# Dealing the most populated experts into shared pairs, and more identity products in TensorE's pauses

### What is the reference?

```python
def hierarchical_moe(h, w_group, b_group, w_router, b_router, w_gate, w_up, w_down):
    ...
    g_logits = (xt @ w_group).astype(jnp.float32) + b_group.astype(jnp.float32)
    ...
    _, g_idx = lax.top_k(g_logits, 1)
    ...
    top_v, top_i = lax.top_k(e_sel, TOP_K)
    top_w = jax.nn.softmax(top_v, axis=-1)
    ...
    for g in range(N_GROUPS):
        for e in range(EXPERTS_PER_GROUP):
            hid = jax.nn.silu(xt @ w_gate[g, e]) * (xt @ w_up[g, e])
            y = y + ((gate[:, g, e:e + 1].astype(hid.dtype) * hid) @ w_down[g, e]).astype(jnp.float32)
```

### Which lines change?

The table of places is filled in another way: behind places 0 to 7, ranks 8 to 23 go to four runs of four places, and ranks 24 to 31 to four pairs of neighbouring places, so that ranks 30 and 31 share a pair (places 14 and 15), and so do 28 and 29 (20 and 21), 26 and 27 (8 and 9), 24 and 25 (26 and 27). Before, ranks 31 and 30 were at places 14 and 22. The identity products ahead of the selection become 22 instead of 8, and those ahead of the last combination 34 instead of 20; the 4 in between stay.

```diff
-            ranks(0, 6, 1, [[1, 6]], 0)
-            for c in range(3):
-                ranks(7 + c, 31, 4, [[3, 6]], 6 + c)
-            for place, rank in ((6, 26), (10, 28), (14, 31), (18, 29), (22, 30), (26, 27), (30, 25), (31, 24)):
-                ranks(place, place + 1, 1, [[1, 1]], rank)
+            ranks(0, 8, 1, [[1, 8]], 0)
+            for place, rank in ((10, 8), (16, 12), (22, 16), (28, 20)):
+                ranks(place, place + 4, 1, [[1, 4]], rank)
+            for place, rank in ((8, 26), (14, 30), (20, 28), (26, 24)):
+                ranks(place, place + 2, 1, [[1, 2]], rank)
...
             pe.wait_ge(consts_ok, 1)
-            for i in range(8):
+            for i in range(22):
                 nc.tensor.matmul(PS[:, 0, 0:P], ident[:, :], ident[:, :], start=True, stop=True)
             pe.wait_ge(chosen_ok, 1)
...
-            for i in range(20):
+            for i in range(34):
                 nc.tensor.matmul(PS[:, 0, 0:P], ident[:, :], ident[:, :], start=True, stop=True)
```

### What does the profiler show before the change?

The page is one execution under the profiler, slowest core; times in us unless marked ns, Lnnn a source line. Parts: engine busy times, 40 slices in busy tenths (PEclk is TensorE's granted clock), DMA queues, the critical chain, the costliest instruction groups (busy, mean ns, idle before and its releaser), DMA issues.

```text
span 1006.1 us, 16045 instructions
## 1 busy us (share of the span) xinstructions
PE 955.9 (95%) x5172; PEld 598.3 (59%) x5173; DVE 439.3 (44%) x1137; ACT 271.2 (27%) x563; POOL 72.8 (7%) x117
## 2 busy tenths in 40 slices
PE   6989999899899998997999999999999999999995
PEld 6778887567688985786444444444444444444452
DVE  3963222666558336376343333332233322333327
ACT  3433222777541233112211111121111121111110
POOL 0100000400002000022010000000000000000001
PEclk9999999999999999998999999999999999999998
DMA  9743222203203211257299999999999998999936
GB/s 342 255 130 139 87 84 83 75 8 109 83 28 109 90 34 79 52 199 321 84 350 423 420 421 421 421 423 421 417 421 422 422 422 348 422 422 422 422 111 233
DMA packets 56336, 255.91 MB, mean 254 GB/s; under 512 B 9377, under 2 KB 11425, under 8 KB 31713
## 3 DMA queue, kind: packets, MB, share of 16 engines
q1 hardware_dynamic: 50464, 248.60, 62.0%
q0 software_dynamic: 2752, 4.20, 1.2%
q10 hardware_dynamic: 3072, 2.46, 0.8%
HBM read 248.89 MB, written 11.34 MB: 259 GB/s over the span
## 4 chain that ended last, share of the span: by engine, by line
PE 86%; DVE 7%; ACT 3%; issue 2%; DMA 1%; SPq 0%; DVEq 0%; ACTq 0%; POOLq 0%
PE PS L1846 23%; PE PS L1856 12%; PE PS L1456 9%; PE PS L1458 9%; PE PS L1457 9%; PE PS L1771 8%; PE PS L1563 2%; PE PS L1785 2%; PE PS L1579 2%; DVE w_lo L970 2%; PE PS L1897 2%; PE PS L1678 1%; PE PS L1446 1%; PE PS L1550 1%; PE PS L1848 1%
## 5 line engine op out<-in xcount | busy, mean ns | idle before, releaser
L1848 PE MATMUL PS<-units,Q 128*64 128x512 f32 x560 | 245.9, 592 | 0.0
L1846 PE MATMUL PS<-units,Q 128*64 128x512 f32 x400 | 175.9, 592 | 0.0
L1856 PE MATMUL PS<-units,Q 128*64 128x512 f32 x280 | 126.5, 596 | 5.9 <-DVE Q L1384 5.9
L1858 PE MATMUL PS<-units,Q 128*64 128x512 f32 x280 | 127.0, 598 | 0.0
L1846 PEld LDWEIGHTS PS<-units,Q 128*64 128x64 f32 x400 | 54.6, 137 | 105.8 <-issue 105.6
L1369 DVE TENSOR_TENSOR Q<-lnB,PS 64x256 f32<-64x256 f32 x70 | 26.8, 422 | 138.8 <-ACT lnB L879 138.7
L879 ACT ACTIVATE lnB<-PS 64x256 f32<-64x256 f32 x70 | 23.1, 382 | 217.5 <-PE PS L1848 217.5
L1856 PEld LDWEIGHTS PS<-units,Q 128*64 128x64 f32 x280 | 35.7, 136 | 68.6 <-issue 66.7
L1848 PEld LDWEIGHTS PS<-units,Q 128*64 128x64 f32 x560 | 76.5, 137 | 0.0
L1456 PE MATMUL PS<-aT_hi,w_hi 128*128 128x512 f32 (+1 forms) x200 | 71.4, 357 | 0.0
L1374 DVE COPY R<-PS 64x512 f32<-64x512 f32 x35 | 24.2, 693 | 107.5 <-PE PS L1858 107.5
(11 more groups left out here) (273 smaller groups left out, 1629.1 us busy)
## 6 DMA issues: line engine op xcount, KB each, us to landing
units<-in_w_up SPq DMA_DIRECT2D x64, 1024.0 KB, 15.8
units<-in_w_down SPq DMA_DIRECT2D x64, 1024.0 KB, 13.7
units<-in_w_gate SPq DMA_DIRECT2D x48, 1024.0 KB, 14.6
H<-in_w_gate SPq DMA_DIRECT2D x16, 1024.0 KB, 15.2
units<-in_w_in SPq DMA_DIRECT2D x4, 2048.0 KB, 8.4
units<-in_xkv SPq DMA_DIRECT2D x3, 2048.0 KB, 14.5
units<-in_w_out SPq DMA_DIRECT2D x2, 2048.0 KB, 7.9
units<-in_xq SPq DMA_DIRECT2D x2, 2048.0 KB, 8.5
```

What stands on the lines that cost most here:

```text
L1846: nc.tensor.matmul(PS[0:HALF, s, :], xgT(u)[:, k, slots], gate[:, k, :], start=(k == 0), stop=(k == KC - 1))
L1848: last = nc.tensor.matmul(PS[HALF:P, s, :], xgT(u)[:, k, slots], up_w(u)[:, k, :], start=(k == 0), stop=(k == KC - 1))
L1856: nc.tensor.matmul(PS[0:HALF, 5 + s, :], hidT(u)[:, k, slots], down_w(u)[:, k, 0:512], start=(k == 0), stop=(k == FC - 1))
L1858: last = nc.tensor.matmul(PS[HALF:P, 5 + s, :], hidT(u)[:, k, slots], down_w(u)[:, k, 512:1024], start=(k == 0), stop=(k == FC - 1))
```

### How fast was the old version?

| | |
|---|---|
| time, median of 3 runs (lowest to highest) | 1006.33 us (1005.96 to 1007.63) |
| time of the profiled execution, its span | 1007.86 us, 1006.1 us |
| TensorE busy, VectorE busy, ScalarE busy | 95%, 44%, 27% |
| stretch 500 to 940 us (expert loop): TensorE busy, DMA share, mean rate | 434.25 of 440 us, 1.00, 410 GB/s |
| most slices of the loop; the slice around 840 us | 421 to 423 GB/s; 348 GB/s |
| one weight load | 1024 KB (an expert has six) |
| granted clock 465 to 470, 470 to 475, 475 to 480 us | 0.70, 0.61, 1.00 |
| granted clock 980 to 985, 985 to 990, 990 to 995 us | 1.00, 0.66, 1.00 |

### What was expected?

The prediction took TensorE to set the time in the expert loop. Its terms, -5.2 - 1.6 - 0.6 + 1.0 = -6.4 us, gave 999.9 us, with a range of 997.5 to 1003.5 us.

### Faster or slower?

Change in run time: -0.18%.

The changed kernel takes 1004.91 us (median of 13 runs, 1003.74 to 1007.27) against 1006.5 us before (13 runs, 1005.9 to 1007.65): a ratio of 0.9982, interval 0.9975 to 0.999. That is 1.6 us faster, where 6.4 us were forecast. The profiled execution took 1005.19 us, its span is 1003.5 us.

A forecast was written before the change was run, and what follows sets the result against it.

The forecast's parts named there:

- the lag: Expert loop: weight transfers fall 8 to 10 us further behind over eight light turns, close to the slack.
- one preparation of second blocks less: Expert loop: one turn of 33.23 us becomes one of 28.07 us, 5.2 us saved, all on the path.
- waits for weights in the light turns behind: Expert loop, eight light turns after the last heavy pair: late weight transfers cost TensorE 1 us of waits.
- 14 more products ahead of the selection: Before the gather: products nearly fill TensorE's 3.96 us wait, so eight gather records avoid the lower clock; 1.6 us saved.
- 14 more products ahead of the combination: Kernel's end: VectorE's 0.94 us wait for half-clock products shrinks, 0.6 us saved.
- The strongest case for the other side: Expert loop: eight light turns outrun transfers by some 9 us, TensorE stalls, its clock falls, 1009 us; chance of slower 0.05.

### Why was the prediction wrong: the lag was seen, and its price was set too low?

The main cause: dealing the two fullest experts into one pair saves 5.2 us of TensorE's work, and 3.9 us of that comes back as waits for weights in the last two turns of the expert loop. The extra identity products change nothing measurable in the median: the kernel before with these products alone had a ratio of 0.9999 (0.999 to 1.0008). Together the kernel gains 1.6 us (1006.5 to 1004.9). Below, a heavy turn is one in which an expert has a second block of tokens, a light turn one without, and the lag is the time from a load's issue to its landing.

| step | forecast | measured |
|---|---|---|
| one preparation of second blocks less | -5.2 us | -5.2 us (loops of 489.11 and 483.89 us, both with half of the down weights) |
| waits for weights in the light turns behind | +1.0 us | +3.9 us (changed kernel's loop 487.78 us with full loads, 483.89 with lighter ones) |
| 14 more products ahead of the selection | -1.6 us | -0.2 us at most (20.96 us instead of 21.19 from the residual sum ahead of the routing to the first transposes) |
| 14 more products ahead of the combination | -0.6 us | 0.0 us (22.37 us instead of 22.32 from the last transposes to VectorE's statistics of the second tile; 23.06 with the products alone) |
| sum | -6.4 us | -1.5 us by the traces, -1.6 us by the times |

- The saved preparation was read rightly. A turn that also prepares a heavy pair took 33.2 us and one that prepares a light pair 28.1 us; one such turn is gone, and where the weights are not late the whole 5.2 us is gained.
- The waits for weights are the term that was mis-sized, and this is most of the miss. The mechanism was named: in a light turn TensorE needs 28.05 us and the transfers about 30, so each one adds to the lag, and only heavy turns let it shrink. (The transfers need some 30.5 us by an estimate from the trace: the 12.6 MB of weights leave out the result rows that go to DRAM, 1.28 MB in five light turns, and with them the 2.5 us of lag per turn come out.) But 1 us was allowed for a lag that was itself estimated to grow 8 to 10 us beyond the 19.3 us read. That came to 27 to 29 us; the largest lag without a wait is about 26 us, as 25.5 us cost none and 26.9 us did, and beyond that each microsecond of lag is one of TensorE's time. So 1 to 3 us of waits already followed from the forecast's own lag. The loads landed 26.9 us after their issue, and the last two turns took 60.06 us instead of 56.1. With the heavy pair three turns earlier, three more light turns followed, the waits came to 11.8 us in the last five turns instead of 4.0 in the last two, and the kernel took 1013.5 us, some 7 us more than before the change. With half of each down weight left out the waits were gone, and the change took 1000.3 us against 1006.6 for the kernel before with the same loads.
- What was overlooked is that the shared heavy turn wastes transfer time. A heavy expert is the time in which the loads catch up, and the room for loading ahead is one pair. Two heavy turns apart repay the lag twice. One double turn repays it once, and then the transfers stand still: 8.1 us of idle transfers by the rates of the slices, before 4.4 us. With the 5.2 us by which TensorE is shorter, the 3.7 us more make 8.9 us of extra lag, an estimate within the 8 to 10 us that were forecast: the lag was sized well, its price was not.
- The strongest case for the other side, that the light turns outrun the transfers, was thus what happened, at 3.9 us of waits instead of the 9 us that it named. The stalls were 1.6 us or less each, and the granted clock stayed at 1.00 (2.4 GHz) in every stretch from 900 to 966 us, so the fall of the clock forecast with them did not come.
- The products ahead of the selection were expected to keep the clock up, so that the gather would not begin at 1.2 GHz. They ran at the full rate and shortened the wait from 3.96 to 0.8 us (they took 3.1 us more, 5.18 instead of 2.05, where 3.6 us were forecast), and yet the first seven records of the gather were slow (0.63 us each behind the first, where a full-clock one has 0.40), before eight; between 470 and 475 us the mean granted clock was 0.77, before 0.61. Nor could the gather start earlier: it waits for rows that VectorE picks, and began 2.45 us behind the selection, before 2.46. The time that faster products gave turned into a 0.94 us wait for those rows. The Trainium skill ("TensorE: Matmul & The Clock Gate", Part 1 on the HAM clock gate) says that in three measured kernels the gate passed half of the clock pulses or all of them, 1.2 or 2.4 GHz, and nothing in between. The traces agree, with start-to-start times of 0.43 and 0.23 us of these records and a short change between them.
- The products at the end did keep the clock up: 1.00 instead of 0.66 from 985 to 990 us, and VectorE no longer waits 0.94 us for the first combined tile. But the rows of the first tile came back from DRAM later in the kernels with 34 products: VectorE's statistics of that tile began 17.2, 17.3, 17.7 and 17.9 us behind the last transposes in four kernels, 16.2 us in two with 20. So the gain was gone before it counted. The traces hold a lead: in the four, a packet of the instruction queue moved 8 to 12 us behind the last transposes, where SyncE issues the loads of these rows, and the longest such issue took 1.07 to 1.55 us; in the two, the packet came 17 us or more behind them, and the longest issue took 0.57 and 0.89 us. Whether this is how the products delay the rows was not tried and stays open.
- The median hides that the products may help in some runs. In four of eleven runs with the products alone the mean granted clock was 0.994 or 0.995 and the time 1004.8 to 1005.7 us; in the other seven it was 0.992 or less and the time 1006.6 us or more. Of 31 runs without them none was above 0.993. All traces with 22 and 34 products show executions at 0.992 or less, so what is read from them above holds for such executions alone.

The rate at which the transfers saturate is 420 to 425 GB/s in the slices of the loop. The Trainium skill ("DMA: Bandwidth & Descriptors", the section Bandwidth) has 425 GB/s for a 16 MB read by a single core, issued from GpSimd. The trace agrees, with loads issued from SyncE and a DMA share of 1.00 or more in every stretch from 900 to 960 us, so the transfers had no rate in reserve with which to make up the lag.

### What carries over to other kernels?

A stream that is a little slower than the work in common turns, and faster in rare heavy ones, is a tank: read the landing time turn by turn, find the highest that costs no wait (25.5 us here), and add the growth per turn (2.5 us) to see when it overflows. Beyond that point each microsecond saved on the busy engine buys a wait, so space the heavy turns so that none of them empties the queue and no stretch of light turns overfills it. Three placings of the two fullest experts were run here (in the eighth and the twelfth pair, both in the eighth, both in the fifth), and only the first had no waits on loads. Before filling a pause with products to hold a clock, look at what the next instruction waits for: here it was another engine, and the pause only moved.

### What did the runs show that was not expected?

The clock can still be at half rate at the start of real work behind a pause that was filled: after 44 records of identity products at the full rate, a wait of 0.82 us, fourteen short bf16 products, eight more records at the full rate and a wait of 0.94 us, the gather ran its first seven records at 1.2 GHz. By stretches of half a microsecond the granted clock of the changed kernel was 1.00 up to 468.5 us, 0.50 from 469 to 472 us and 1.00 again from 472.5 us; before, it was 0.50 from 467.5 to 473.5 us. The products put off the fall and did not keep it from the gather. And stalls of up to 1.9 us on late weights, up to nine in the last five turns of the kernel with the heavy pair moved forward, left the page's mean clock at 0.9 or more of full speed in every slice of the loop.
